# Final RMSNorm of the second token half applied per token, after the transposes, instead of per channel block before them

## The diff under test

For the second half, DVE writes each new block times the gain into `weighed` (three buffers) directly behind the residual addition. Behind down tile `do`, PE sums the squares of block `do - 1` by tokens (four matmuls with the squares as weights and one column of ones, into 4 columns of bank 7) and transposes the weighed block into banks 3 to 6, one bank per token chunk; these banks hold four blocks each. The channels 0 to 511 are evicted unscaled to `ylast` behind tile 4, the channels 512 to 1023 at the end with the root factor, which is now one number per partition and token chunk (`rtok`, 128 x 4); `dve_last` scales the first part in SBUF. The down tiles of the second half and the first half's output transposes rotate over banks 0 to 2 alone. The squares of this half are no longer added on DVE ahead of PE. The first half's output chunks are evicted one tile earlier (behind `dc` 2 to 5 instead of 3 to 6).

```diff
--- before.py
+++ after.py
...
@@ -229,6 +237,7 @@
         ssqk = sb("ssqk", [128, 16], F32)
         ssqq = [sb(f"ssqq{k}", [128, NH], F32) for k in range(2)]
         rc = sb("rc", [128, 8], F32)
+        rtok = sb("rtok", [128, 4], F32)
         sq = [sb(f"sq{i}", [128, H], BF16) for i in range(4)]
         rstd = sb("rstd", [128, T], F32)
         with contextlib.ExitStack() as es:
@@ -293,6 +302,11 @@
                         knr = sb("knr", [128, 8, NKV, HD], BF16, es2)
                     with contextlib.ExitStack() as es2:
                         sqx = [sb(f"sqx{i}", [128, H], BF16, es2) for i in range(4)]
+
+                with contextlib.ExitStack() as es:
+
+                    ylast = [sb(f"ylast{i}", [128, D], F32, es) for i in range(4)]
+                    weighed = [sb(f"weighed{i}", [128, H], F32, es) for i in range(3)]
 
                 with contextlib.ExitStack() as es:
                     sb("pad_act0", [128, FC, H], BF16, es)
@@ -497,7 +511,7 @@
 
         def added(s, tt):
 
-            return s in (N_LRU, 3, N_FIN) or (s == N_ATT and tt == 0)
+            return s in (N_LRU, 3) or (s in (N_ATT, N_FIN) and tt == 0)
 
         def by_pe(s, tt, dc):
 
@@ -573,6 +587,8 @@
                     pe_bound_all()
             banks.skip.update((6, 7))
             for tt in range(TT):
+                if f == 3 and tt == 1:
+                    banks.skip.update((3, 4, 5))
                 for do in range(DC):
                     key = ("dn", f, do)
                     slot, s_in, want = slot_view(key)
@@ -597,6 +613,9 @@
                         pe_sumsq(s + 1, 0, do - 1)
                     elif tt == 1 and do == 0:
                         pe_sumsq(s + 1, 0, 7)
+                    elif f == 3 and tt == 1:
+                        pe_token_sums(do - 1)
+                        pe_turn_weighed(do - 1)
                     elif tt == 1 and do >= 2:
                         pe_sumsq(s + 1, 1, do - 2)
                         if do == DC - 1 and f != 2:
@@ -608,6 +627,34 @@
                         pe_front(do)
                     if f == 3 and tt == 1 and 2 <= do < 6:
                         pe_y(do - 2)
+
+        def pe_token_sums(do):
+
+            s = N_FIN
+            if do == 0:
+                _, _, freed = banks.take(("ss", s, 1), fixed=7, counts=False)
+                if freed:
+                    PE.wait_ge(*freed)
+            PE.wait_ge(squared[s], DC + do + 1)
+            for c in range(4):
+                mm = PE.matmul(ps[7][:, c:c + 1], sq[do % 4][:, c * 128:(c + 1) * 128], ones_b[:, 0:1],
+                               start=(do == 0 and c == 0), stop=(do == DC - 1 and c == 3))
+            mm.then_inc(sq_summed[s], 1)
+
+        def pe_turn_weighed(do):
+
+            PE.wait_ge(weighed_at, do + 1)
+            if do == 4:
+                PE.wait_ge(raw_lo, 2)
+                PE.wait_ge(raw_hi, 2)
+            for c in range(4):
+                if do == 0:
+                    _, _, freed = banks.take(("ylast", c), fixed=3 + c, counts=False)
+                    if freed:
+                        PE.wait_ge(*freed)
+                mm = PE.transpose(ps[3 + c][:, (do % 4) * 128:(do % 4 + 1) * 128],
+                                  weighed[do % 3][:, c * 128:(c + 1) * 128], ident[:])
+            mm.then_inc(weighed_turned, 1)
 
         def pe_y(tc):
             for hf in range(2):
@@ -1011,9 +1058,8 @@
             pe_ffn(2)
             pe_att()
             pe_ffn(3)
-            pe_sumsq(N_FIN, 1, 7)
-            for tc in range(4, 8):
-                pe_y(tc)
+            pe_token_sums(7)
+            pe_turn_weighed(7)
 
         def whole(key):
 
@@ -1072,18 +1118,37 @@
                     act_apply(s, 0, dc)
             for dc in range(lead, DC):
                 act_sq(s, 1, dc)
-                if s == N_FIN and 3 <= dc < 7:
-                    act_y(dc - 3)
+                if s == N_FIN and 2 <= dc < 6:
+                    act_y(dc - 2)
+                if s == N_FIN and dc == 4:
+                    act_raw(0)
+                    act_raw(1)
                 if s == N_ATT:
                     act_front(dc)
             if whole_norm:
                 act_rstd(s, 1)
 
+        def act_raw(c):
+
+            ACT.wait_ge(weighed_turned, 4)
+            ACT.activation(out=ylast[c][:, 0:512], in_=ps[3 + c][:], func=AF.Copy).then_inc(raw_lo, 1)
+
+        def act_last():
+            s = N_FIN
+            wait_square_used(ACT, s, 2 * DC - 1)
+            ACT.activation(out=rtok[:], in_=ps[7][:, 0:4], func=AF.Ln, bias=eps_sb[:, 0:1],
+                           scale=1.0 / D).then_inc(token_rstd, 1)
+            ACT.wait_ge(token_rstd, 1)
+            ACT.activation(out=rtok[:], in_=rtok[:], func=AF.Exp, scale=-0.5).then_inc(token_rstd, 1)
+            ACT.wait_ge(token_rstd, 2)
+            ACT.wait_ge(weighed_turned, 8)
+            for c in range(3):
+                ACT.activation(out=ylast[c][:, 512:1024], in_=ps[3 + c][:], func=AF.Identity,
+                               scale=rtok[:, c:c + 1]).then_inc(last_lo, 1)
+
         def act_y(tc):
             p, s_full, n = whole(("y", tc, 0))
             ACT.wait_ge(s_full, n)
-            if tc >= 4:
-                ACT.wait_ge(y_outs[tc % 4], 16)
             ACT.activation(out=ytok[tc % 4][:, 0:512], in_=p[:], func=AF.Copy).then_inc(y_lo, 1)
 
         def act_ffn(f):
@@ -1102,7 +1167,7 @@
                 if f == 2 and k == 38:
                     ACT.wait_ge(nb_at, 15)
                     ACT.activation(out=nbias[:], in_=bm1[:, 3:4], func=AF.Sqrt).then_inc(nb_root, 1)
-            act_norm(s + 1, 1)
+            act_norm(s + 1, 1, f < 3)
 
         def act_lru():
             s = N_LRU
@@ -1312,8 +1377,7 @@
             act_ffn(2)
             act_att()
             act_ffn(3)
-            for tc in range(4, 8):
-                act_y(tc)
+            act_last()
 
 
         def dve_mod(idx):
@@ -1404,11 +1468,34 @@
                                      in1=xT[:, do, half(tt)], op0=ALU.mult,
                                      op1=ALU.add).then_inc(x_new[s], 1)
 
+        def dve_weigh(do):
+
+            if do >= 3:
+                DVE.wait_ge(weighed_turned, do - 2)
+            DVE.wait_ge(x_new[N_FIN - 1], DC + do + 1)
+            DVE.tensor_scalar_mul(out=weighed[do % 3][:], in0=xT[:, do, half(1)],
+                                  scalar1=fg_sb[:, do:do + 1]).then_inc(weighed_at, 1)
+
+        def dve_raw(c):
+
+            DVE.wait_ge(weighed_turned, 4)
+            DVE.tensor_copy(out=ylast[c][:, 0:512], in_=ps[3 + c][:]).then_inc(raw_hi, 1)
+
+        def dve_last():
+            DVE.wait_ge(token_rstd, 2)
+            for c in (0, 1, 2, 3):
+                if c < 2:
+                    DVE.wait_ge(raw_lo, c + 1)
+                DVE.tensor_scalar_mul(out=ylast[c][:, 0:512], in0=ylast[c][:, 0:512],
+                                      scalar1=rtok[:, c:c + 1]).then_inc(last_hi, 1)
+                if c == 1:
+                    DVE.wait_ge(weighed_turned, 8)
+                    DVE.tensor_scalar_mul(out=ylast[3][:, 512:1024], in0=ps[6][:],
+                                          scalar1=rtok[:, 3:4]).then_inc(last_hi, 1)
+
         def dve_y(tc):
             p, s_full, n = whole(("y", tc, 1))
             DVE.wait_ge(s_full, n)
-            if tc >= 4:
-                DVE.wait_ge(y_outs[tc % 4], 16)
             DVE.tensor_copy(out=ytok[tc % 4][:, 512:1024], in_=p[:]).then_inc(y_hi, 1)
 
         def dve_add_squares(s, tt, dc):
@@ -1441,6 +1528,8 @@
                 dve_rope_tables()
             for do in range(lead):
                 dve_resid(s, key, 1, do)
+                if s + 1 == N_FIN:
+                    dve_weigh(do)
             if s + 1 < N_FIN:
                 dve_coef(s + 1)
             for dc in range(DC):
@@ -1453,8 +1542,13 @@
                 dve_add_squares(s + 1, 1, do - 1)
                 if f == 2:
                     dve_front(do)
-                if s + 1 == N_FIN and 3 <= do < 7:
-                    dve_y(do - 3)
+                if s + 1 == N_FIN:
+                    dve_weigh(do)
+                if s + 1 == N_FIN and 2 <= do < 6:
+                    dve_y(do - 2)
+                if s + 1 == N_FIN and do == 4:
+                    dve_raw(2)
+                    dve_raw(3)
 
         def dve_ffn(f):
             s = N_FFN[f]
@@ -1880,10 +1974,7 @@
             dve_ffn(2)
             dve_att()
             dve_ffn(3)
-            for dc in range(DC):
-                dve_fin(1, dc)
-            for tc in range(4, 8):
-                dve_y(tc)
+            dve_last()
 
 
         def pool_program():
@@ -1939,10 +2030,14 @@
                 SP.wait_ge(kn_at, 7 * tc + 2)
                 SP.dma_start(out=nk_out[tc * 128:(tc + 1) * 128, :], in_=kvst[tc // 4][:, tc % 4, 0:256]).then_inc(kv_out, 16)
                 SP.dma_start(out=nv_out[tc * 128:(tc + 1) * 128, :], in_=kvst[tc // 4][:, tc % 4, 256:512]).then_inc(kv_out, 16)
```

(17 more changed lines are left out.)

## What the kernel has to compute

```python
def rmsnorm(x, g):
    xf = x.astype(F32)
    y = xf * lax.rsqrt(jnp.mean(xf * xf, axis=-1, keepdims=True) + EPS)
    return (y * g.astype(F32)).astype(x.dtype)
...
        xp = xp + 0.5 * sub_gate(mp, 2) * swiglu(sub_in(xp, g, mp, 2), ffn_w_gu[layer, 1], ffn_w_down[layer, 1])
        xs = xs + 0.5 * sub_gate(ms, 2) * swiglu(sub_in(xs, g, ms, 2), ffn_w_gu[layer, 1], ffn_w_down[layer, 1])

    y_prompt = rmsnorm(xp, final_g)
    y_sample = rmsnorm(xs, final_g)
```

## Where the time went without the edit

| | before |
|---|---|
| time, median of 3 runs | 1428.87 us (1428.07 to 1506.91) |
| profiled execution: its own time / its span | 1428.42 us / 1427.4 us (slowest core; cores 1421.8 to 1427.4) |
| PE busy | 1289.6 us, 90% |
| DVE busy | 555.7 us, 39% |
| ACT busy | 548.2 us, 38% |
| chain that ended last, share of the span | PE 76%, ACT 10%, DVE 7%, issue 5% |
| eight output transfers of 512 KB, issue to landing | 2.6 to 4.6 us, median 3.3 |
| granted PE clock 1369.7 to 1407.2 (second half's down tiles) | 1.00 |
| granted PE clock 1407.2 to 1416.5 / 1416.5 to 1422.0 | 0.81 / 0.71 |

### Profiler output for the unedited kernel

How to read it: one execution, slowest core, us unless ns; L and a number is a source line. 1 busy time by engine, 2 the same in 40 slices (tenths; PEclk the granted TensorE clock), 3 DMA queues, 4 the chain that set the end, 5 groups by cost and what they waited for, 6 DMA issues and landing times.

```text
span 1427.4 us, 21377 instructions; the slowest of 8 cores (1421.8 to 1427.4 us)
## 1 busy us (share of the span) xinstructions
PE 1289.6 (90%) x7667; PEld 639.7 (45%) x7667; DVE 555.7 (39%) x932; ACT 548.2 (38%) x720; POOL 119.9 (8%) x229
## 2 busy tenths in 40 slices
PE   3799999956667999999999999998899999999996
PEld 2344444422223434444444444454666544444443
DVE  2411112347887521212333222258555443112234
ACT  3611111369996631111341112154688744111122
POOL 2111100001111100000001111110000010000000
PEclk9899999977777999999999999999899999999998
DMA  8999870217898954641338999950200347452002
GB/s 191 169 172 163 140 117 8 37 30 88 108 144 123 167 112 80 104 85 30 64 57 141 167 149 149 172 86 15 60 2 2 60 67 120 82 105 42 0 16 104
DMA packets 41662, 133.14 MB, mean 93 GB/s; under 512 B 7704, under 2 KB 10960, under 8 KB 41432
## 3 DMA queue, kind: packets, MB, share of 16 engines
q0 software_dynamic: 33168, 119.81, 52.1%
q1 hardware_dynamic: 7664, 11.73, 2.4%
q10 hardware_dynamic: 728, 0.23, 0.1%
HBM read 245.22 MB, written 6.32 MB: 176 GB/s over the span
## 4 chain that ended last, share of the span: by engine, by line
PE 76%; ACT 10%; DVE 7%; issue 5%; ACTq 1%; DMA 1%; DVEq 0%
PE pss L557 40%; PE pss L590 20%; PE pss L910 3%; PE pss L768 3%; PE pss L935 2%; PE pss L866 2%; PE pss L653 2%; ACT s_hT L1052 2%; DVE s_xn L1386 1%; PE pss L474 1%; PE pss L666 1%; ACT s_ra L1158 1%; ACT s_ra L1152 1%; ACT s_tm L1163 1%; ACT s_PT L1239 1%
## 5 line engine op out<-in xcount | busy, mean ns | idle before, releaser
L557 PE MATMUL pss<-s_hT,s_unit 128*128 128x512 bf16 x2816 | 617.3, 381 | 8.3 <-ACT s_hT L1052 5.4
L557 PEld LDWEIGHTS pss<-s_hT,s_unit 128*128 128x128 bf16 x2816 | 274.3, 98 | 339.1 <-issue 15.9
L590 PE MATMUL pss<-s_act,s_unit 128*128 128x512 bf16 x1408 | 308.6, 379 | 0.0
L1471 DVE TENSOR_TENSOR s_act<-s_sg,pss 128x512 bf16<-128x512 f32 x176 | 120.5, 687 | 468.8 <-PE pss L557 436.9
L1099 ACT ACTIVATE s_sg<-pss 128x512 f32<-128x512 f32 x176 | 104.4, 596 | 455.1 <-PE pss L557 455.0
L590 PEld LDWEIGHTS pss<-s_act,s_unit 128*128 128x128 bf16 x1408 | 137.2, 98 | 162.3
L1034 ACT ACTIVATE s_sq<-s_xT 128x512 bf16<-128x512 f32 x104 | 63.8, 628 | 274.9 <-DVE s_xT L1403 266.8
L1403 DVE SCALAR_TENSOR_TENSOR s_xT<-pss,s_coefg,s_xT 128x512 f32<-128x512 f32 x96 | 70.7, 749 | 208.0 <-PE pss L590 184.2
L1239 ACT ACTIVATE s_PT<-pss,s_maskb 128x1024 bf16<-128x1024 f32 x96 | 103.3, 1113 | 27.2 <-PE pss L910 26.3
L1902 POOL DMA_DIRECT2D s_unit<-ffn_w_gu x88 | 46.8, 540 | 520.9 <-PE pss L557 206.5
L653 PE MATMUL pss<-s_hT,s_unit 128*128 128x512 bf16 x256 | 67.9, 431 | 9.0 <-ACT s_hT L1052 7.4
(11 more groups left out here) (164 smaller groups left out, 848.9 us busy)
## 6 DMA issues: line engine op xcount, KB each, us to landing
s_unit<-ffn_w_gu POOLq DMA_DIRECT2D x88, 512.0 KB, 10.0
s_unit<-mod_w POOLq DMA_DIRECT2D x72, 512.0 KB, 12.0
s_unit<-ffn_w_down POOLq DMA_DIRECT2D x32, 704.0 KB, 8.0
s_xtok<-xin SPq DMA_DIRECT2D x8, 512.0 KB, 10.8
s_unit<-lru_w_in POOLq DMA_DIRECT2D x16, 256.0 KB, 6.3
y<-s_ytok SPq DMA_DIRECT2D x8, 512.0 KB, 3.3
s_unit<-att_w_qkv POOLq DMA_DIRECT2D x6, 512.0 KB, 16.2
s_unit<-lru_w_out POOLq DMA_DIRECT2D x4, 512.0 KB, 8.6
```

What stands on the lines that cost most here:

```text
L557: mm = PE.matmul(ps[b][:], sv[:, dc, g, :], hT[:, dc, half(tt)], start=(dc == 0), stop=(dc == DC - 1))
L590: mm = PE.matmul(ps[b][:], sv[:, fc, :], act[tt][:, fc, :], start=(fc == 0), stop=(fc == FC - 1))
L1471: DVE.tensor_tensor(out=act[tt][:, j, :], in0=sg[k % 4][:], in1=p[:], op=ALU.mult).then_inc(prod_at[f], 1)
```

## Timing with the edit

About level: a run takes 0.37% less time than it did.

The changed kernel takes 1423.84 us (median of 7 runs, 1423.25 to 1424.63) against 1429.13 us of the kernel before on the same chip: ratio 0.9963, 95% interval 0.9953 to 0.9974, so 5.3 us or 0.37% faster. All ratios here compare fast runs alone; one of the seven runs of the kernel before was slow (1506.91 us). The profiled execution took 1423.84 us, its span is 1422.8 us (cores 1419.4 to 1422.8), 4.6 us less than the span before.

The account below looks back on a forecast made before the run. PE was taken as the limit up to 1407.2 us, with a serial tail to 1427.4 behind it. The last down tile ends 5.4 us later, the tail shrinks by 9.4: net -4.0 us, 1424.9 us, range 1422.5 to 1428.0.

Parts of the forecast that it names:

- Insertions between the tiles: In PE's stream ahead of the last down tile's end: four transposes 0.44 us plus four sums 0.35 us, six times 0.79.
- PE waits some 0.7 us for block 1: Second half's start: DVE, busy with first-half scaling until 1379.5, delivers block 1 late, so PE waits some 0.7 us.
- 5.4 forecast: End of the last down tile: insertions of 4.7 us and the 0.7 us wait make it 5.4 us later, at 1412.6.
- With three PSUM banks for the tiles each bank's reader is done before the next tile wants it: Second half's down tiles: with banks 0 to 2 alone, no tile should wait for its bank; no cost was counted.
- DVE's five last operations: In the new tail: four operations at 0.54 to 0.69 us and one from PSUM at 0.69, 3.2 us.
- 4.7 us for the last store: At the very end, behind the last DVE operation: the last store takes 4.7 us, as in the kernel before.
- The whole tail behind the last tile: From the last down tile's end to the kernel's end: residual, square, sums, root, DVE operations and store, 10.8 us instead of 20.2.
- The dip of PE's clock goes with the old transposes: In the old tail's transposes: PE's dip to a granted clock of 0.71 disappears, already counted in the 9.4 us.
- The strongest way to the other side: Between the tiles: insertions of 1.3 us, 7.8 in all, plus 2 us of waits, net 0.4 us slower, 1429.3; no chance given.

## Looking back

### Why the prediction was right, and which of its terms were off

The prediction was 1424.9 us, range 1422.5 to 1428.0, and 4.0 us of gain; measured were 1423.84 us, 5.3 us less than before (interval 3.7 to 6.7). The direction and the mechanism held, and the time lay inside the range; that it came so close is in part luck, as the errors of single terms went both ways. The main cause of the gain is that the root factor moved to the token side of the transposes: the scaling of eight blocks on DVE (5.4 us) and then the 32 transposes (5.2 us) no longer stand one after the other between the root factor and the eviction. From the last residual addition to the last DVE operation the slowest core needs 5.1 us instead of 15.4. Of that 10.3 us, PE's stream ahead of it takes back 4.6 us and the stores 1.1 us: 4.6 us are left in the span.

- *Insertions between the tiles, said to be 0.79 us each, 4.7 us in six.* Mis-sized: 0.58 us each, 3.5 us. Four one-column sums cost 0.08 us of the chain, not the estimated 0.35; the four transposes cost 0.50, not 0.44. That they are paid in full was right for five of the six: with the transposes behind six blocks issued twice the last tile came 2.2 us later, five times 0.43 us, and the kernel took 1425.6 us. The first set only shortened a wait.
- *PE waits some 0.7 us for block 1, the second block of this half, delivered late because DVE is busy with the first half's scaling.* Mis-sized: PE idled 1.57 us for the square, where 0.36 us of idle time stood before, 1.2 us net. The two errors cancel in part, and the last residual addition starts 4.6 us later than before against 5.4 forecast.
- *With three PSUM banks for the tiles each bank's reader is done before the next tile wants it.* This held in the changed kernel, where no tile waited for a bank, but not for three banks as such. With the three banks and earlier evictions alone PE waited ahead of the tiles, which followed at 5.91 us instead of 5.62, and the last tile's addition came 1.3 us later; the kernel's time did not move (ratio 1.0003, 0.9993 to 1.0012), so these parts gave none of the gain. With the transposes taken out from between the tiles the period was 5.91 us again, so the inserted work, period 6.20 us, seems to stand in part where that wait would be.
- *DVE's five last operations, 3.2 us.* Mis-sized: 2.3 us from the start of the first to the end of the last (1414.60 to 1416.93). An operation on SBUF alone took 0.44 us in a run of two, the one from PSUM 0.75. By the Trainium skill, "VectorE: DVE Perf Modes", "Why PSUM operands drop a tier", a float32 operation with one tensor runs faster with all of it in SBUF than with a PSUM operand; the trace agrees (0.44 against 0.75 us).
- *4.7 us for the last store.* This step failed: it took the time behind the last DVE operation from the kernel before, where 0.87 MB of the last 2.1 MB had left by then. In the changed kernel only 0.31 MB had, and the time is 5.9 us, as four stores of 512 KB queue on DMA engines that are full at some 400 GB/s from 1417 to 1421. With half the bytes stored it fell to 2.8 to 4.5 us and the kernel took 1421.4 us. So the earlier end of the DVE operations was partly given back here. The whole tail behind the last tile, forecast at 10.8 us, took some 11 us (1411.75 to 1422.8): the errors of the DVE operations (0.9 us too much) and of the store (1.2 us too little) nearly cancel, and that is luck.
- *The dip of PE's clock goes with the old transposes.* Right: before, the 32 transposes began at a granted clock of 0.50 behind 7.27 us of idle time and took 5.2 us. In the changed kernel the last four began behind 1.21 us of idle time at 1.00.
- *The strongest way to the other side, insertions of 1.3 us each, as each matmul in them costs 163 ns.* It did not come: the one-column matmuls that read 163 ns each in the profile before overlap, and their mean duration is not their price on the chain. In the changed kernel they still read 0.24 us for four, yet add 0.08.

What the prediction did not see is that the places between the tiles were a costly way to hide the transposes. With all 32 of them put behind the last tile, six banks for the tiles again, and the sums and gain operations placed so that neither delays PE, the kernel took 1419.7 us, by its ratio 8.9 us less than before (interval 7.0 to 10.9): the last residual addition came 4.1 us earlier than in the changed kernel (36.5 against 40.6 us from ACT's table load for the first half's root factor), and the way from there to the last DVE operation grew only from 5.1 to 5.5 us. PE would idle behind the last tile anyway, for the addition, the square and the root. Not all of the 4.1 us is the price of the transposes: 2.4 us of it lie ahead of the first half's output transposes, where PE no longer waits for block 1's square. A first kernel of that kind, with three banks and the gain operation ahead of the addition, took 1423.6 us, the time of the change, because its own waits, and on four cores a clock dip, ate most of it: its last residual addition came 39.1 us behind the table load on four cores and 40.5 to 40.7 us on the others. How much of these each was worth on its own was not tried.

### What to carry to other kernels

A factor per token can be put on after a transpose, where it is one number per partition and rides on the eviction; this takes a whole pass off the serial end. Before work is moved from a tail into a saturated engine's stream, look at which gaps of the tail would hold it: here the kernel that put the transposes into PE's waits for the last square and root, and placed the work between the tiles so that nothing waited for it, was 3.6 us faster than the one that put them between the tiles. When the compute of a tail shrinks, compare the rate of its stores with what the DMA engines reach, for the end may hang on bytes next.

### What the runs showed of the hardware

The granted clock fell after an idle time of 2.09 us of PE on some cores only. In the kernel with late transposes and that idle time (2.08 to 2.09 us on all cores), cores 3, 4, 6 and 7 go down to 0.77, 0.57, 0.60 and 0.60 in a stretch of 4 us after it, and the other four stay at 1.00. In the changed kernel, with 1.57 us of idle time, all eight stay at 1.00 in the same stretches (1376 to 1400). A tile of 22 matmuls that ran partly at the lower level took 6.12 us instead of 4.91.

Transposes alone were enough to bring the clock back: in the kernel before, PE does nothing but float32 transposes from 1416.60 to the end, and its stretches (us, then busy time and instructions of PE, PEld, DVE, ACT and POOL, granted clock, DMA share, GB/s) go from the lower level, 0.50 or 1.2 GHz, to the upper one, 1.00 or 2.4 GHz, while they run:

```profile
1418.00:1419.00 1.00, 1.00 (x7) 1.00 (x6) 0.29 (x1) 0.43 (x1) 0.00 (x0) 0.50 0.00 0
1419.00:1420.00 1.00, 1.00 (x7) 1.00 (x6) 0.40 (x1) 0.46 (x1) 0.00 (x0) 0.63 0.00 0
1420.00:1421.00 1.00, 1.00 (x12) 1.00 (x11) 0.69 (x1) 0.49 (x2) 0.00 (x0) 1.00 0.79 303
```

The instructions per microsecond rise from 7 to 12. The Trainium skill, "TensorE: Matmul & The Clock Gate", "Part 4: PE-mode transpose", says that the full clock does not engage for transposes; this trace differs, and the measurement decides. In the kernel of 1419.7 us, with all 32 transposes behind the last tile and no idle time ahead of them, the slowest core's granted clock was 1.00 throughout them.
